# Rotary partners by small DMA copies in place of a permutation matmul

**Profiler page.** One profiled execution on the slowest core, in us unless ns is written; L12 is line 12 of the kernel. 1 busy time (PEld: TensorE's weight loads), 2 busy tenths in 40 slices (PEclk: granted clock), 3 DMA queues, 4 the chain that ended last, 5 costly groups with the idle time before them and its releaser, 6 DMA issues.

```text
span 1224.3 us, 18454 instructions
## 1 busy us (share of the span) xinstructions
PE 1157.6 (95%) x6844; PEld 800.6 (65%) x6844; DVE 561.1 (46%) x1008; ACT 365.0 (30%) x669; POOL 80.2 (7%) x72
## 2 busy tenths in 40 slices
PE   4999999999979999999979999999999799999996
PEld 4988888889964444444459888888889744444443
DVE  3487865543553222222255878664534442222223
ACT  4455543323431111111044545523324411111111
POOL 2131110010000000000013211100000000000000
PEclk9999999999989999999989999999999899999999
DMA  9793432326669699999567533322156776999991
GB/s 312 211 303 138 138 138 69 104 79 238 269 274 381 236 410 422 424 426 424 212 233 221 185 138 127 133 85 104 69 217 263 311 312 260 406 426 427 424 425 47
DMA packets 82427, 306.77 MB, mean 251 GB/s; under 512 B 22608, under 2 KB 32912, under 8 KB 69168
## 3 DMA queue, kind: packets, MB, share of 16 engines
q1 hardware_dynamic: 81072, 303.37, 64.2%
q0 software_dynamic: 992, 1.35, 0.6%
q10 hardware_dynamic: 288, 1.05, 0.2%
HBM read 305.33 MB, written 2.95 MB: 252 GB/s over the span
## 4 chain that ended last, share of the span: by engine, by line
PE 83%; DVE 6%; issue 4%; SPq 3%; DMA 2%; ACT 2%; DVEq 0%; ACTq 0%
PE bank L702 25%; PE bank L945 18%; PE bank L976 9%; PE bank L914 6%; PE bank L848 6%; PE bank L993 3%; PE bank L869 3%; SPq L459 2%; PE bank L764 2%; PE bank L820 2%; DMA copies<-in_na_rpb 1%; PE bank L785 1%; PE bank L874 1%; PE bank L950 1%; PE bank L715 1%
## 5 line engine op out<-in xcount | busy, mean ns | idle before, releaser
L1287 DVE TENSOR_TENSOR w_lo<-ring,w_hi 128x1024 fp32r<-128x1024 f32 x148 | 183.7, 1257 | 181.9 <-ACT w_hi L1054 180.8
L702 PE MATMUL bank<-xn_hi,w_hi 128*128 128x256 f32 x832 | 210.9, 291 | 5.7 <-DVE xn_lo L1307 5.7
L945 PE MATMUL bank<-ring,zone_p 128*64 128x512 f32 x928 | 209.4, 594 | 2.1 <-DVE zone_p L1533 2.1
L1054 ACT ACTIVATE w_hi<-ring 128x1024 fp32r<-128x1024 f32 x148 | 154.2, 1057 | 182.5 <-PE bank L702 157.2
L702 PE MATMUL bank<-xn_lo,w_hi 128*128 128x256 f32 x832 | 205.6, 284 | 0.0
L702 PEld LDWEIGHTS bank<-xn_hi,w_hi 128*128 128x128 f32 x832 | 160.4, 193 | 13.9 <-issue 6.8
L702 PEld LDWEIGHTS bank<-xn_lo,w_hi 128*128 128x128 f32 x832 | 160.7, 193 | 0.2
L945 PEld LDWEIGHTS bank<-ring,zone_p 128*64 128x64 f32 x928 | 69.3, 137 | 129.7 <-issue 129.7
L702 PE MATMUL bank<-xn_hi,w_lo 128*128 128x256 f32 x832 | 116.8, 283 | 0.0
L976 PE MATMUL bank<-ring,zone_t 128*64 128x512 f32 x512 | 113.4, 595 | 0.0
L702 PEld LDWEIGHTS bank<-xn_hi,w_lo 128*128 128x128 f32 x832 | 107.5, 192 | 0.0
(11 more groups left out here) (214 smaller groups left out, 1472.4 us busy)
## 6 DMA issues: line engine op xcount, KB each, us to landing
ring<-in_w SPq DMA_DIRECT2D x90, 2048.0 KB, 12.4
ring<-in_w_in SPq DMA_DIRECT2D x32, 2048.0 KB, 8.6
early<-in_w SPq DMA_DIRECT2D x6, 2048.0 KB, 10.1
ring<-in_w_o SPq DMA_DIRECT2D x8, 1024.0 KB, 8.4
ring<-in_w SPq DMA_DIRECT2D x6, 1024.0 KB, 6.8
ring<-in_w_pa SPq DMA_DIRECT2D x2, 2048.0 KB, 7.4
ring<-in_w_pb SPq DMA_DIRECT2D x2, 2048.0 KB, 7.5
zone_b<-copies SPq DMA_DIRECT2D x48, 64.0 KB, 2.7
```

Of the source, the lines that this page charges most:

```text
L702: last = pe.matmul(o, lhs, rhs, start=(first and k == ks[0] and w is w_h and x_ is xn_hi3), stop=(done and low == 1 and k == ks[-1]))
L945: last = pe.matmul(o[i * CAP:i * CAP + CAP, :], xgT[:, k, i * CAP:i * CAP + CAP], w[i][:, k, :], start=(k == 0), stop=(k == KD - 1))
L1054: nc.scalar.activation(part_of(w_hi, n, half), weights_of(n, half), ACT.Copy).then_inc(S["hi_s"], 1)
L1287: V.tensor_tensor(part_of(w_lo, n, half), weights_of(n, half), part_of(w_hi, n, half).bitcast(F32), ALU.subtract).then_inc(S["lo_v"], 1)
```

**Timings so far.**

| | us |
|---|---|
| median of 3 runs (range) | 1226.23 (1224.14 to 1227.42) |
| profiled execution | 1226.01 |
| its span in the profile | 1224.3 |
| TensorE busy | 1157.6 (95%) |
| VectorE busy | 561.1 (46%) |
| ScalarE busy | 365.0 (30%) |
| GpSimd busy | 80.2 (7%) |

**Reference program.**

```python
def partial_rope(x, cos, sin):
    half = ROPE_DIM // 2                      # ROPE_DIM = 16
    xr = x[..., :ROPE_DIM].astype(jnp.float32)
    x1, x2 = xr[..., :half], xr[..., half:]
    c = cos[None, :, None, :]
    s = sin[None, :, None, :]
    rot = jnp.concatenate([x1 * c - x2 * s, x2 * c + x1 * s], axis=-1).astype(x.dtype)
    return jnp.concatenate([rot, x[..., ROPE_DIM:]], axis=-1)

def hybrid_mixer(xn, w_in, ...):
    proj = xn @ w_in
    qa, ka, va, qb, kb, vb, qc, kc, vc, ga, gb, gc = jnp.split(proj, cuts, axis=-1)
    ya = neighbourhood_attention(heads(qa, 8), heads(ka, 8), heads(va, 8), rpb)
    qb = partial_rope(heads(qb, 8), cos, sin)   # and kb
    yb = differential_attention(qb, kb, vb, lam, lam_init, subln_g)
    yc = dilated_mixture(partial_rope(heads(qc, 12), cos, sin), partial_rope(heads(kc, 12), cos, sin), heads(vc, 12))
    merged = (jax.nn.sigmoid(ga) * (ya @ w_pa) + jax.nn.sigmoid(gb) * (yb @ w_pb)
              + jax.nn.sigmoid(gc) * (yc @ w_pc))
    return merged @ w_o
```

**Modification.** The permutation matmul, its constants and its semaphore are gone. GpSimd issues, for every rotary unit, four DMA copies of 8 rows (2 KB each) from `pre` into a buffer `turned_rows`, each group of 8 rows to the place of its partner; then it multiplies by the cosines into a second new buffer. There are two of each buffer; VectorE clears both `turned_rows` once per layer. VectorE waits for the four copies, multiplies by the sines, waits for the cosine product and adds. The whole rotary step stands one unit later in `TIMELINE`: after the second unit that follows it, not the first.

```diff
@@ timeline()
-        if u - 1 in ROPE:
-            steps.append(("swap", UNITS[u - 1][0], u - 1))
+        if u - 2 in ROPE:
+            steps.append(("swap", UNITS[u - 2][0], u - 2))
@@ buffers
+        turned_rows = [zone_c[:, :], zone_q1[:, 10 * T:12 * T]]
+        straight = [zone_q1[:, 6 * T:8 * T], zone_q1[:, 8 * T:10 * T]]
-        swap = cf[:, C_SWAP:C_SWAP + P]
@@ GpSimd
                     if kind == "swap":
                         i = ROPE.index(n)
                         pool.wait_ge(S["unit_s"], l * N_UNITS + n + 1)
-                        if i > 0:
-                            pool.wait_ge(S["rope_v"], l * len(ROPE) + i)
-                        nc.gpsimd.tensor_tensor(zone_c[:, :].rearrange("p (i t) -> p i t", i=2),
+                        nc.gpsimd.tensor_tensor(unused_p[:, i:i + 1], eps1, eps1, ALU.add)
+                        for at in (0, 8, DH, DH + 8):
+                            to = at + 8 if at % DH == 0 else at - 8
+                            pool.dma_start(turned_rows[i % 2][to:to + 8, :],
+                                           pre[at:at + 8, n % 2, :]).then_inc(S[f"swap_in{i % 2}"], 16)
+                        nc.gpsimd.tensor_tensor(straight[i % 2].rearrange("p (i t) -> p i t", i=2),
                                                 pre[:, n % 2, :].rearrange("p (i t) -> p i t", i=2),
                                                 cos2, ALU.mult).then_inc(S["cos_p"], 1)
@@ TensorE
-                    elif kind == "swap":
-                        i = ROPE.index(n)
-                        pe.wait_ge(S["unit_s"], l * N_UNITS + n + 1)
-                        if i > 0:
-                            pe.wait_ge(S["rope_v"], l * len(ROPE) + i)
-                        pe.matmul(bank[6][:, :], swap, pre[:, n % 2, :], start=True, stop=True).then_inc(S["swap_pe"], 1)
@@ VectorE, at the start of each layer
                 split_lo(1, l)
+                for z in turned_rows:
+                    chain(V.memset(z, 0.0))
@@ VectorE, the rotary step
-                        dve.wait_ge(S["swap_pe"], l * len(ROPE) + i + 1)
+                        dve.wait_ge(S[f"swap_in{i % 2}"], (l * (len(ROPE) // 2) + i // 2 + 1) * 4 * 16)
+                        x2 = straight[i % 2].rearrange("p (i t) -> p i t", i=2)
+                        c2 = turned_rows[i % 2].rearrange("p (i t) -> p i t", i=2)
+                        chain(V.tensor_tensor(c2, c2, sin2, ALU.mult))
                         dve.wait_ge(S["cos_p"], l * len(ROPE) + i + 1)
-                        o2 = bank[6][:, :].rearrange("p (i t) -> p i t", i=2)
-                        x2 = pre[:, n % 2, :].rearrange("p (i t) -> p i t", i=2)
-                        c2 = zone_c[:, :].rearrange("p (i t) -> p i t", i=2)
-                        chain(V.tensor_tensor(x2, o2, sin2, ALU.mult))
                         turned_pair = (q_of if role == "q" else k_of)[b_][:, 2 * pr:2 * pr + 2, :]
                         V.tensor_tensor(turned_pair, x2, c2, ALU.add).then_inc(S["rope_v"], 1)
```

More of the change, by code:

```diff
@@ L67 @@
 N_LOADS = 11
-C_IDENT, C_SWAP, C_COS, C_SIN = 0, 128, 256, 512
-C_IOTA, C_W16, C_THR, C_EIDX, C_JROW, C_LINIT = 768, 896, 912, 944, 976, 984
-C_KEEP = 988
+C_IDENT, C_COS, C_SIN = 0, 128, 384
+C_IOTA, C_W16, C_THR, C_EIDX, C_JROW, C_LINIT = 640, 768, 784, 816, 848, 856
+C_KEEP = 860
 C_TRI, C_IDB, C_ONE, C_MASKA = C_KEEP, C_KEEP + 128, C_KEEP + 256, C_KEEP + 384
@@ L91, in constants @@
         if d < 2 * half:
-            partner = q + half if d < half else q - half
-            c[partner, C_SWAP + q] = 1.0
             c[q, C_COS:C_COS + T] = cos[d % half]
@@ L339, in build @@
         ss4 = small(8).rearrange("p (t n) -> p t n", t=TT)
-        eps1, eps2, unused = small(1), small(1), small(1)
+        eps1, eps2, unused, unused_p = small(1), small(1), small(1), small(len(ROPE))
         lam_pr, lam_e = small(2), small(2)
@@ L369, in build @@
             sq std_s xh_v turned x_hi_s x_lo_v sq2 ss_v rstd_v xh_s turned_h hT_in_s
-            hi_s lo_v v_pe half_pe unit_pe unit_s swap_pe cos_p rope_v vstep bias_p
+            hi_s lo_v v_pe half_pe unit_pe unit_s swap_in0 swap_in1 cos_p rope_v vstep bias_p
             score_pe scoreA_v max_v exp_s prob_v turn_pe turn_v pv_pe y_s yb_p inv_v msq_s ms_pe std_b
```

**After the run.** New time over old: 1.0179, so slower.

The kernel after takes 1247.87 us (median of 4 runs, 1247.11 to 1248.96) against 1226.14 us: the ratio is 1.0179, with a 95% interval of 1.0162 to 1.0197. It is 21.7 us slower, outside the predicted range and on the other side.

A forecast was written before the change was run, and what follows sets the result against it. It took VectorE and ScalarE to bound branch A's attention and TensorE alone from 130 us. Savings of 10.3, 5.4 and 2.8 us sum to 18.5, less 2 us of costs: 1210 us predicted, range 1202 to 1221, against 1226.14 before.

The forecast's parts named there:

- the other side: Slower, chance 0.08: issues and landings outlast a unit, VectorE stalls 1.2 us more at each of 20 steps, about 1250 us.
- Each swap matmul of branch C: From 130 us TensorE alone is the chain; removing twelve swap matmuls of 0.86 us there saves 10.3 us.
- the swap matmul was to hold back the rotary multiply: Branch A's attention, 70 to 100 us: VectorE could multiply right after its split; 0.9 us for three swaps per layer, 5.4 us.
- The later step: Rotary step one unit later moves a VectorE pair from branch A's bound steps to a light one: 1.4 us a layer, 2.8.
- ScalarE's copy: Its copy into zone_s waits for the rotary step of two units earlier, about 2 us later, in time to spare.
- Issue and landing: GpSimd's four copies per rotary unit arrive 7 to 8 us after ScalarE's copy, needed at 8.3 to 9.6: mostly hidden.
- The two clears: Two 128x512 clears per layer cost VectorE about 1 us before unit 1, perhaps 1 us in all on the path.

**Why the prediction was wrong.**

**Main cause.** GpSimd's issuing of the 80 small copies cost the time, through VectorE. The same kernel with the same copies issued by SyncE took 1231.39 us in place of 1247.87; in the profiles it reached the end of the second mixer at 950.13 us, against 969.27 with GpSimd issuing and 950.40 without any copies. So 19.1 us of the 21.7 us by which the kernel after is behind the one before (947.60) at that point go with the issuing; some 4 of them lie in stretches in which TensorE had the lower clock, told of below. Conversely, GpSimd's issues added to the kernel before, with nothing else changed, made it 0.63% (7.6 us) slower.

The mechanism is in VectorE's rows, and it has two parts. The issues hold some operations of VectorE, and they push GpSimd's own cosine product back by 2 us, into another of them. An operation on two columns takes 0.17 us before, 1.27 us inside GpSimd's 2.02 us of issues, and 1.09 us beside the 1.30 us product that follows them, while operations between them that read PSUM keep their 0.68 us. In the stage of branch B's attention these small operations stand between the maxima and the exponentials, on the chain that sets the pace, and a round went from 9.22 to 11.12 us. Over the kernel, this group of 16 small operations grew from 3.5 to 14.3 us and VectorE's part of the weight splits from 183.7 to 194.8 us; with SyncE as issuer they took 6.8 and 182.5 us. How the loss divides between the issues and the product that they push back was not measured by a run of its own.

The Trainium skill ("SBUF — State Buffer", Who interferes with whom) says that VectorE's second pair of SBUF ports is shared with GpSimd under an exclusive lock held for a whole instruction, that `tensor_scalar` can take it when its operands meet the conditions, and that `tensor_reduce` never does on this chip. The trace agrees in which operations are held: 0.17 us became 1.27 us and 1.94 us for the first, 0.68 us stayed for the second. It does not bear out a hold for the whole of an issue: with the issues added to the kernel before, such an operation began 0.6 us into the four issues and kept its 0.17 us. The Trainium skill also says ("DMA: Bandwidth & Descriptors", SWDGE vs HWDGE vs iDMA) that for a DMA issued from GpSimd its own cores write the descriptors, and that hardware makes them for those of ScalarE and SyncE. The recovery with SyncE as issuer agrees with that.

Step by step:

- **Each swap matmul of branch C was taken to stand on the chain with 0.86 us, twelve of them 10.3 us.** This failed in the rounds of branch B's attention. The chain of waits goes through one of two rounds that are nearly equal. VectorE's round (split, rotary multiply, copy, maxima, softmax weights, next split) was 9.22 us already before, its split started right behind the softmax weights, and its rotary multiply right behind the split, without waiting for the matmul. Taking the matmul away shortens only the other round. Behind these rounds TensorE does set the pace, and there the matmuls were worth what was said: with matmul and copies both gone, at the old place, the kernel made up 1.7 us on the kernel before from unit 18 to unit 20 of each layer (6.2 us behind, then 4.5; 13.2, then 11.5), two matmuls of 0.86 us. That is 3.4 us of the 10.3, and other costs outweighed them: the last mixer split of this kernel came 10.3 us later than before, and with the step at its new place 2.8 us later. A run in which nothing but the matmul is gone was not made.
- **In the stage of branch A the swap matmul was to hold back the rotary multiply by 0.9 us, six times, 5.4 us.** This failed, and it was a misreading. The 1.09 us in the chain ahead of the multiply at 94.29 us are the second half of VectorE's own split. The matmul had run at 87.97 to 88.99 us, over 5 us earlier, and the multiply starts as soon as the split ends, in the kernel before:

```profile
87.97 1.02 PE L715 MATMUL bank<-zone_s,cf 128*128 128x512 f32 x2
...
92.01 2.36 DVE L1287 TENSOR_TENSOR w_lo<-ring,w_hi 128x1024 fp32r<-128x1024 f32 x2
94.29 0.68 DVE L1340 TENSOR_TENSOR zone_s<-bank,cf 128x512 f32<-128x512 f32 x1
```

- **The later step was to take 1.4 us a layer out of bound steps of branch A.** The mechanism was there and the sum was not. The shift alone in the kernel before was 3.1 us ahead at unit 12 of the first layer, gave 2.3 us back by unit 14, and lost another 3.0 us between units 18 and 22. In the whole it made the kernel 0.57% (6.3 us) slower.
- **ScalarE's copy was to wait 2 us longer, in time it has to spare.** This failed for the value units: TensorE needs that copy there and waited 4.7 us for it in two waits of the first layer of the kernel after, and 4.5 us in two of the second. With the shift alone they were 1.0 us in the first layer.
- **Issue and landing were to stay mostly hidden.** True for what it named, and it priced the wrong thing. An issue took 0.51 us of GpSimd and not 1, the landing 2.4 us in the median and 5.9 us at most, and the waits of VectorE in both mixers name no copy. What the issues do to VectorE had no term in the sum, and this is the omission that turned the sign.
- **The two clears were to cost perhaps 1 us on the path.** They cost next to nothing: with SyncE issuing, clears included, unit 2 of the first layer was split 0.1 us later than before.
- **The other side was given as about 1250 us, with VectorE stalling for issues and landings that are longer than a unit.** That the time came near was luck, as the mechanism was not the one: VectorE waited for no landing, and with a landing but another issuer (SyncE) the kernel took 1231.39 us.

**What else moved.** The change also dropped a wait: GpSimd may begin its product before the previous rotary step is done. In the kernel before, that wait placed the product (135.89 to 137.18 us) nearly within the stretch in which VectorE reads PSUM. Without copies the product starts later in the round and one small operation takes 0.94 us, a round 10.08 us. At the old place it meets the rotary multiply, 1.78 us in place of 0.68. With the shift alone, where that wait stays, the operations keep their 0.17 us and the rounds take 9.22 and 9.46 us, so in these rounds the growth to 10.08 us is the product's new place and not the later step. The shift alone cost 6.3 us over the whole kernel, though, no less than the 4.8 us (1.0041, 1.0027 to 1.0056) that remain with SyncE as issuer. A run with the wait put back was not made, so how these 4.8 us divide is open. The profiles of these two kernels, 1226.9 and 1224.3 us, differ by less than their medians do, and the ten runs with SyncE as issuer roughly follow their mean granted clock: 1228.58 us at 0.985, 1236.48 us at 0.976.

TensorE's granted clock adds a part. In a stretch of the gates of the kernel after, a part ran at the lower of the two levels (1.2 in place of 2.4 GHz), where the kernel before had the full clock (windows of both kernels; after the five engines' busy times comes the mean granted clock):

```profile
200.00:210.00 10.00, 7.89 (x54) 7.68 (x53) 4.92 (x7) 1.06 (x1) 0.00 (x0) 0.83 0.59 211
```

```profile
190.00:200.00 10.00, 8.41 (x67) 8.00 (x66) 5.93 (x7) 1.07 (x2) 0.00 (x0) 1.00 0.63 209
```

From the split of unit 23 to that of unit 24 it takes 11.38 us in place of 9.89, in both layers: 3.0 us of the 21.7. With SyncE as issuer the same step takes 9.89 us in both layers at the full clock, though TensorE is busy for as little there (7.88 us of 10), and without any copies it took 11.37 us in the first layer, at 0.83 again. A second such place is unit 20 of the second layer, where TensorE alone is on the chain: from the first half of its split to the second it takes 4.30 us, with a granted clock of 0.66 from 796 to 801 us, against 2.72 us before and 3.22 us with SyncE as issuer, both at the full clock. Together these are some 4 us inside the 19.1 us above. Why the clock fell in the one kernel and not in the other, and how much of this belongs to the issuing, is open.

**What to carry to other kernels.**

Before work is given to GpSimd, look at what VectorE does in that stretch of its timeline. In these kernels DMA issues and products of GpSimd were harmless beside VectorE's copies and maxima from PSUM (0.68 us throughout), and lengthened its `TENSOR_SCALAR` operations on SBUF (0.17 us to between 0.64 and 1.94 us) and its weight splits (2.35 us to 4.52 us for two). Here small copies belonged to an engine that nobody waits for; on ScalarE the same four issues cost more (1257.83 us) than on GpSimd (1247.87 us). An operation that the chain of waits names is worth its length only if no other engine's round is as long, so measure the period of each engine's round before counting on it, and treat a wait that a second buffer makes unnecessary as one that may have been placing work well.

**What the runs showed that was not expected.**

- A single DMA issue of 16 KB from SBUF to SBUF held GpSimd 0.51 us in the median, and ScalarE 0.63 to 0.65 us, in which ScalarE's own work waited; a weight load of 2 MB held SyncE 0.37 us.
- An operation of VectorE on 128x2 elements took 1.94 us, eleven times its 0.17 us, and ended with GpSimd's product (142.30 against 142.26 us). The same operation 0.8 us earlier, inside GpSimd's issues, kept its 0.17 us.
- A kernel with neither swap matmuls nor copies, its rotary step at the old place, was 10.3 us behind at the end of the second mixer, and in its rounds what had grown was the rotary multiply beside GpSimd's earlier product (1.78 us for 0.68).
